# Opening of an eight-core mixer-block kernel: groups of four input chunks, the root first, and three weight tiles accumulated group by group

## The chip, the cores and the metric

One Trainium2 chip, eight cores, one launch. Each core works on one of the eight sequences of the batch by itself, with the same weights; the cores exchange nothing. The metric is the device time of the slowest core in microseconds. A core has TensorE (PE: matmuls; PEld: its weight loads), VectorE (DVE), ScalarE (ACT), GpSimd (POOL) and SyncE (SP); here the last two issue transfers.

## What is computed

One transformer-like block with adaLN conditioning. Only its beginning matters here:

```
cond = silu(c)
mod = (cond @ w_ada + b_ada)                     # 6 x 2048 columns
sh1, sc1, gt1, sh2, sc2, gt2 = split(mod, 6)
h = rmsnorm(x, norm1_w) * (1.0 + sc1) + sh1      # x: 2048 positions x 2048
x = x + gt1 * hybrid_mixer(h, ...)               # proj = h @ w_in, 8 HGRN2 heads, 4 GLA heads, gates, w_o
h = rmsnorm(x, norm2_w) * (1.0 + sc2) + sh2
x = x + gt2 * swiglu(h, w_ffn_in, w_ffn_out)
return rmsnorm(x, final_norm_w)
```

A GLA head (kind 'B') needs from `proj` two value tiles (v0, v1), a key tile k, a query tile q and two gate tiles (g0, g1), and a decay from a 16-wide low-rank projection of `h` (`gkl`) times `w_gk2`: `log_sigmoid(...)/16`, summed along the sequence inside chunks, with exponentials of the sum and of its negative.

## The kernel before

Features lie on the partitions: `x` and `h` of a core are 16 chunks of 128 features x positions. The 2048 positions are worked in two stages `s` of 1024 (two halves `hf` of 512 columns, a bank of PSUM each). A weight tile gives 128 output features: 16 matmuls of 128x512 per half (`pe_half`, L402), 32 per tile. Everything is ordered by hand with semaphores; each engine has one program.

**Tiles.** Weights go through a ring of 7 slots of 512 KB (`load`, L1575), issued by GpSimd in a fixed order, converted from 4-byte to 2-byte numbers under way. The load of tile i waits until the user of tile i-7 is done; GpSimd's queue is in order, so a blocked load blocks the ones behind it.

**The opening** (`tensor_program`, `scalar_program`, `vector_program`, before `pe_heads`). SyncE issues the 16 input chunks of stage 0 (`xall`, L1664). The modulation `cond @ w_ada` is worked in blocks of 512 columns, each of four parts (`pe_ada_part`, L473: four matmuls on one tile of `w_ada`); a block's row of 512 numbers is evicted by ScalarE (`act_row_pd`, L928), turned into four columns of 128 partitions by eight small matmuls (`pe_ada_turn`, L483), and added to the bias by VectorE (`dve_turn`, L1120). Blocks 0 to 3 are the shift of the first norm, 4 to 7 its scale; each gives the four columns of four chunks. Eight blocks, 32 parts, are done here in the order 0 to 7; after each block the squares of two input chunks (ScalarE, L1101; summed on TensorE by `pe_squares`, L464). Then: the root `rsA` (`act_rsqrt`, L791 and L793), `a1 = (1 + scale) * norm1_w` over all 16 columns at once (L1538), 16 scalings `xall[c] *= rsA` on VectorE (L1542), and the hidden chunks `hT[c] = xall[c]*a1[c] + shift[c]`, the even ones on ScalarE (L1106) as their scaling is done, the odd ones on VectorE (L1546) after all scalings.

**Head 0**, a GLA head, follows (`pe_heads`): it waits for all chunks, does the low-rank projection (`pe_gk_low`, L508, 32 narrow matmuls), and then slot by slot v0, (the gate's matmuls `w_gk2`, L523), v1, k, q, g0, g1, one half per slot, in the four banks 0 to 3 taken in turn (`pd_use`; `wait_pair_free` lets a pair of banks be written again when both its halves were read). ScalarE's program for the head has the same slots: v0 is evicted in slots 0 and 1 (L797), the gate's exponential and logarithm in slot 2 (L842, L846), then v1's first half; in slot 3 four exponentials of the running sum (`act_decays`, L867 and L869), which wait for VectorE's scans (L1179) and sums (L1160), then v1's second half. VectorE multiplies k's halves out of PSUM by the exponentials (slots 4 and 5, L1166) and q's in slots 6 and 7 (L1173). Thirteen further modulation blocks are put between the tiles of later heads.

Of the kernel before, what the change touches and what calls it, by code (L numbers as in the profile page):

```python
# [7 lines left out]
BF16 = mybir.dt.bfloat16  # L8
# [8 lines left out]
KB = 1024  # L17
# [98 lines left out]
def build_nc():  # L116
# [19 lines left out]
    with es:  # L136
# [179 lines left out]
        osem = [es.enter_context(nc.semaphore(f"output_stored_{i}")) for i in range(16)]  # L316
        csem = {k: es.enter_context(nc.semaphore(f"constant_landed_{k}")) for k in ('cm', 'm2', 'ident', 'smalls', 'wgk2', 'wgkl', 'm128')}

# [5 lines left out]
        def pair_of(u):  # L324
            return (u % 4) // 2

        def level(u):
            return 2 * (u // 4) + u % 2 + 1

        def pd_use(key):  # L330
# [3 lines left out]
            return u  # L334

        def pd_ap(key, n=512):
            c = (pd.at[key] % 4) * 512
            return PBb[:, c:c + n]

        def wait_product(e, key):  # L340
            u = pd.at[key]
            e.wait_ge(full_pd[pair_of(u)].h, level(u))

        def wait_evicted(e, key):
            u = pd.at[key]
            e.wait_ge(free_pd[pair_of(u)].h, level(u))

        def read_of(key):
            return free_pd[pair_of(pd.at[key])]

# [135 lines left out]
        def row_of(blk):  # L486
            return rowbuf[blk % 2 if blk < 8 else 0]

# [12 lines left out]
        def pe_gk_low(e, s):  # L501
            for hf in range(2):
                u = pd_use(('gkl', s, hf))
                p = pair_of(u)
                wait_pair_free(e, u)
                for kc in range(16):
                    j = kc % 4
                    ins = e.matmul(PBb[32 * j:32 * j + 32, (u % 4) * 512:(u % 4) * 512 + 512], wgkl[:, kc * 32:(kc + 1) * 32], H(hT[kc], hf),  # L508
                                   start=kc < 4, stop=kc >= 12)
                ins.then_inc(full_pd[p].h, full_pd[p].up(('gkl', s, hf)))  # L510
# [288 lines left out]
        def act_front_part(e, s, i, slot):  # L799
# [70 lines left out]

        def act_gk_low(e, s):
            wait_product(e, ('gkl', s, 0))
            wait_product(e, ('gkl', s, 1))
            key = ('gkl', s, 0)
            c = (pd.at[key] % 4) * 512
            e.activation(out=gkl, in_=PBb[:, c:c + 1024], func=AF.Copy).then_inc(read_of(key).h, read_of(key).up(by=2))

# [202 lines left out]
        def scalar_program(e):  # L1080
# [12 lines left out]
            e.wait_ge(act_small.h, act_small.n)  # L1093
            for blk in range(8):
                act_row_pd(e, blk)
                for c in (2 * blk, 2 * blk + 1):
# [6 lines left out]
            e.wait_ge(dve_mod.h, dve_mod.at('a1'))  # L1103
            for c in range(0, 16, 2):
                e.wait_ge(dve_x.h, dve_x.at(('a', c)))
                e.activation(out=hT[c], in_=xall[c], func=AF.Identity, bias=col(mod, c), scale=col(a1, c)).then_inc(  # L1106
                    act_h.h, act_h.up(('h', 0, c)))
            for s in range(NST):
# [414 lines left out]
        def vector_program(e):  # L1523
# [8 lines left out]
            e.tensor_tensor(out=fof, in0=lb, in1=fsc, op=ALU.add).then_inc(dve_small.h, dve_small.up('fof'))  # L1532
            for blk in range(8):
                dve_turn_pd(e, blk)
            dve_self(e, dve_small)
            wait_evicted(e, ('turn', 7))
            wait_evicted(e, ('turn', 6))
            e.scalar_tensor_tensor(out=a1, in0=mod[:, 16:32], scalar=1.0, in1=sm(SM_N1, 16), op0=ALU.add, op1=ALU.mult).then_inc(  # L1538
                dve_mod.h, dve_mod.up('a1'))
            e.wait_ge(act_norm.h, act_norm.at(('rsA',)))  # L1540
            for c in range(16):
                e.tensor_tensor(out=xall[c], in0=xall[c], in1=rsA, op=ALU.mult).then_inc(dve_x.h, dve_x.up(('a', c)))  # L1542
            dve_self(e, dve_mod)
            for c in range(1, 16, 2):
                e.wait_ge(dve_x.h, dve_x.at(('a', c)))
                e.tensor_scalar(out=hT[c], in0=xall[c], scalar1=col(a1, c), scalar2=col(mod, c), op0=ALU.mult, op1=ALU.add).then_inc(  # L1546
                    dve_h.h, dve_h.up(('h', 0, c)))
            e.wait_ge(csem['cm'], 16)
# [45 lines left out]
        def gpsimd_program(e):  # L1594
# [3 lines left out]
            e.dma_start(out=m128, in_=cst_d[:, 1664:2176]).then_inc(csem['m128'], 16)  # L1598
            for blk in range(8):
                load_ada(e, blk, full_pd[pair_of(pd.at[('ada', blk)])], ('ada', blk))  # L1600
            for s in range(NST):
                blk = 8
                for i, (kind, h) in enumerate(HEADS):
                    if kind == 'A':
                        tiles = (('q', h), ('f', 8 + h), ('v0', 16 + h), ('g0', 24 + h))
                    else:
                        tiles = (('v0', 40 + 2 * h), ('v1', 41 + 2 * h), ('k', 36 + h), ('q', 32 + h), ('g0', 48 + 2 * h), ('g1', 49 + 2 * h))
                    for n, (name, at) in enumerate(tiles):
                        load_tile(e, (name, s, i), w_in_d[at])
# [71 lines left out]
        def programs(pe, act, dve, pool, sp):  # L1681
# [3 lines left out]
            for b in banks.values():  # L1685
                b.n = 0
            norm2_at.clear()
            left.clear()
            through.clear()
# [82 lines left out]
```

## Time and profile before

| | us |
|---|---|
| median of 2 runs | 3770.28 (3769.62 to 3770.93) |
| profiled execution, its time | 3765.34 |
| its span on the slowest core (7) | 3764.3 |
| spans of the eight cores | 3741.0 to 3764.3 |
| TensorE busy | 3551.9 (94%) |
| VectorE, ScalarE, GpSimd busy | 1725.4, 958.2, 374.3 |
| transfers | 377.6 MB written, mean 100 GB/s |

All times of the trace are microseconds from the start of the span of core 7. A matmul's length in the trace includes its way through the array, so matmuls overlap, and a run of them is read from its start, its length and its count. "Idle before" names what ended the idle time of an engine. PEclk is the clock granted to TensorE as a share of 2.4 GHz. A DMA share of 1 means that all 16 DMA engines are busy.

### The profile page before, as it was taken

The page shows a single profiled execution, that of the slowest core. Times are in us where ns is not written, and L with a number is a line of the kernel's source. Part 1 is how long each engine was busy: PE and PEld are TensorE (multiplying, and loading weights), DVE is VectorE, ACT ScalarE, POOL GpSimd, SP SyncE. Part 2 cuts the span into 40 slices and gives each one's busy share as a digit, 9 for nine tenths or more (in the row PEclk, how much of TensorE's full clock was granted, in tenths as well). Part 3 has the DMA queues.
Part 4 walks back from the last instruction along what each step waited for, and adds up shares of the span by engine and source line. Part 5 has one row for each costly group of instructions (what it writes and reads, how often), then busy time and mean ns, then how long its engine had stood idle before and what let it go on. Part 6 is the DMA issues. An engine that isn't in the chain of part 4 may idle for free.

```text
span 3764.3 us, 50395 instructions; the slowest of 8 cores (3741.0 to 3764.3 us)
## 1 busy us (share of the span) xinstructions
PE 3551.9 (94%) x17840; PEld 1642.6 (44%) x17840; DVE 1725.4 (46%) x2645; ACT 958.2 (25%) x1385; POOL 374.3 (10%) x712
## 2 busy tenths in 40 slices
PE   2499999999999999999999999999999999999996
PEld 0244444444444444444444444544444444444442
DVE  0243544644425444353544565555524635354453
ACT  1344554411123112010133555521114101010011
POOL 1111111011100111001010000001100010101010
PEclk9999999999999999999999999999999999999998
DMA  9767677366754555545469344334483464554544
GB/s 202 117 101 117 119 124 129 54 104 100 148 122 85 108 105 102 89 81 82 88 138 183 63 67 68 63 65 84 85 176 62 85 90 84 79 90 74 89 78 112
DMA packets 114144, 377.61 MB, mean 100 GB/s; under 512 B 12784, under 2 KB 13296, under 8 KB 113904
## 3 DMA queue, kind: packets, MB, share of 16 engines
q0 software_dynamic: 101952, 331.82, 52.0%
q1 hardware_dynamic: 11952, 42.57, 3.8%
q8 instruction: 153, 2.51, 0.3%
q14 instruction: 87, 0.71, 0.1%
HBM read 672.56 MB, written 16.78 MB: 183 GB/s over the span
## 4 chain that ended last, share of the span: by engine, by line
PE 86%; DMA 8%; DVE 2%; issue 2%; ACT 1%; POOL 0%; DVEq 0%; POOLq 0%; ACTq 0%
PE PB L402 45%; PE PB L417 30%; PE PB L458 6%; DMA WR<-w_ada_l 4%; DMA WR<-w_fi_l 2%; DMA WR<-w_in_l 2%; PE PB L464 1%; PE PB L531 1%; PE PB L473 0%; PE PB L572 0%; DVE R L1296 0%; DVE R L1520 0%; PE PB L602 0%; PE PB L591 0%; PE PB L483 0%
## 5 line engine op out<-in xcount | busy, mean ns | idle before, releaser
L402 PE MATMUL PB<-R,WR 128*128 128x512 bf16 x8064 | 1801.0, 381 | 14.1 <-DVE CS L1120 9.0
L402 PEld LDWEIGHTS PB<-R,WR 128*128 128x128 bf16 x8064 | 783.9, 98 | 951.4 <-issue 44.6
L417 PE MATMUL PB<-R,WR 128*128 128x512 bf16 x3520 | 795.8, 379 | 0.0
L417 PE MATMUL PB<-R 128*128 128x512 bf16 x2640 | 607.3, 380 | 19.3 <-DVE R L1311 13.7
L417 PEld LDWEIGHTS PB<-R,WR 128*128 128x128 bf16 x3520 | 343.5, 98 | 415.4 <-issue 2.9
L417 PEld LDWEIGHTS PB<-R 128*128 128x128 bf16 x2640 | 257.1, 98 | 337.2 <-issue 31.7
L1511 DVE SCALAR_TENSOR_TENSOR R<-PB,CS,R 128x1024 f32<-128x1024 f32 x128 | 164.4, 1284 | 418.6 <-PE PB L402 418.6
L983 ACT ACTIVATE R<-PB 128x512 f32<-128x512 f32 x110 | 65.5, 596 | 685.9 <-PE PB L417 685.9
L458 PE MATMUL PB<-R,WR 128*128 128x512 bf16 x1024 | 226.4, 379 | 5.9 <-DVE R L1358 3.1
L1301 DVE TENSOR_TENSOR R<-PB,R 128x512 f32<-128x512 f32 x110 | 76.1, 692 | 276.8 <-PE PB L417 272.0
L797 ACT ACTIVATE R<-PB 128x512 bf16<-128x512 f32 (+1 forms) x204 | 121.3, 594 | 312.3 <-PE PB L402 311.8
L1575 POOL DMA_DIRECT2D WR<-w_fi_l x176 | 92.9, 531 | 998.8 <-PE PB L417 520.2
L1575 POOL DMA_DIRECT2D WR<-w_in_l x176 | 93.1, 530 | 882.8 <-PE PB L402 721.8
L1296 DVE TENSOR_TENSOR R<-WR 128x1024 bf16<-128x1024 bf16 x220 | 150.4, 684 | 59.8 <-DMA WR<-w_in_l 30.3
L1045 ACT ACTIVATE R<-PB 128x512 f32<-128x512 f32 x82 | 49.0, 597 | 443.9 <-DVE PB L1319 443.9
L458 PEld LDWEIGHTS PB<-R,WR 128*128 128x128 bf16 x1024 | 99.6, 98 | 128.2 <-issue 8.9
L1043 ACT ACTIVATE R<-PB 128x512 f32<-128x512 f32 x82 | 49.0, 597 | 373.6 <-PE PB L417 373.5
L1358 DVE TENSOR_TENSOR R<-PB,R 128x512 f32<-128x512 f32 x128 | 88.2, 691 | 116.8 <-PE PB L458 116.6
L473 PE MATMUL PB<-WR,CS 128*32 128x512 bf16 x384 | 39.3, 459 | 108.1 <-DMA WR<-w_ada_l 108.1
L1222 DVE SCALAR_TENSOR_TENSOR R<-R,PB 128x128 f32<-128x128 f32 (+1 forms) x320 | 119.6, 374 | 41.1 <-DVE R L1222 5.9
L1311 DVE TENSOR_TENSOR R<-PB,R 128x512 f32<-128x512 f32 x110 | 75.9, 690 | 128.6 <-PE PB L417 128.5
L1204 DVE TENSOR_TENSOR R<-PB,CS 128x512 bf16<-128x512 f32 x48 | 33.1, 689 | 217.3 <-PE PB L557 217.3
(127 smaller groups left out, 2452.2 us busy)
## 6 DMA issues: line engine op xcount, KB each, us to landing
WR<-w_in_l POOLq DMA_DIRECT2D x176, 512.0 KB, 6.1
WR<-w_fi_l POOLq DMA_DIRECT2D x176, 512.0 KB, 5.5
WR<-w_ada_l POOLq DMA_DIRECT2D x96, 512.0 KB, 15.0
WR<-w_fo_l POOLq DMA_DIRECT2D x128, 352.0 KB, 4.9
R<-xT SPq DMA_DIRECT2D x48, 512.0 KB, 31.5
WR<-w_o_l POOLq DMA_DIRECT2D x32, 512.0 KB, 15.8
WR<-xT POOLq DMA_DIRECT2D x32, 512.0 KB, 5.6
outT<-R SPq DMA_DIRECT2D x32, 512.0 KB, 6.9
```

The costliest lines, as they stand in the source:

```text
L402: ins = e.matmul(out, w[:, kc * 128:(kc + 1) * 128], H(chunks[kc], hf), start=(kc == 0), stop=(kc == nk - 1))
L417: ins = e.matmul(out, lhs[:, k * 128:(k + 1) * 128], rhs(k), start=first and k == 0, stop=k == 7, skip_group_check=not first)
L458: ins = e.matmul(bank(4 + hf), w[:, kc * 128:(kc + 1) * 128], H(chunks[kc], hf), start=(kc == 0), stop=(kc == 7))
L797: e.activation(out=out, in_=pd_ap(key), func=func, **kw).then_inc(read_of(key).h, read_of(key).up())
L983: e.activation(out=dst, in_=seven_bank(key, 0), func=AF.Copy).then_inc(act_seven.h, act_seven.up((key, 'p1')))
L1222: ins = e.scalar_tensor_tensor(out=state(ci + 1), in0=state(ci), scalar=col(S.ebl, c), in1=bank(bk)[:, sl * dv:(sl + 1) * dv], op0=ALU.mul ...
L1296: e.tensor_tensor(out=out, in0=x, in1=y, op=op).then_inc(dve_sum.h, dve_sum.up((key, name)))
L1301: e.tensor_tensor(out=X.U2[n % 2], in0=seven_bank(key, 1), in1=X.U2[n % 2], op=ALU.add).then_inc(dve_seven.h, dve_seven.up((key, 'u2')))
L1311: e.tensor_tensor(out=X.U3, in0=seven_bank(key, 3), in1=X.U3, op=ALU.add).then_inc(dve_seven.h, dve_seven.up((key, 'c22')))
L1358: e.tensor_tensor(out=dst, in0=bank(4 + hf), in1=dst, op=ALU.mult).then_inc(free[4 + hf].h, free[4 + hf].up())
L1511: e.scalar_tensor_tensor(out=xres[fc], in0=pd_ap(key, 1024), scalar=col(mod, 80 + fc), in1=xres[fc], op0=ALU.mult, op1=ALU.add).then_inc(r ...
L1575: e.dma_start(out=slot_ap(key, n, dt), in_=src).then_inc(wsem[i % NSLOT], 16)
```

## The change

- The blocks are done in the order `OPEN` = 4, 0, 5, 1, 6, 2, 7, 3, so that after each pair of blocks the scale and shift of four chunks are known. The rows accumulate in bank B_S (6) and are turned in bank B_O (7), one block at a time, instead of banks 0 to 3.
- The squares of all 16 chunks are taken in the first two blocks, two chunks after each part, and the root is computed right then.
- VectorE and ScalarE then work by groups g of four chunks: the turns of the group's two blocks, `a1` for four columns, four hidden chunks, and the scalings of the next group.
- Three tiles of head 0 (v0, v1, k) get space of their own (12 KB a partition that is free at this time) instead of ring slots. GpSimd issues them behind the second block's parts. TensorE adds four chunks to all three, both halves (24 matmuls), in the middle of the third, fifth and seventh block (`add_chunks`), and the last four behind the last turn. v0 and v1 use banks 0 to 3, k banks 4 and 5.
- Head 0 of stage 0 then only does the low-rank projection (banks 6 and 7, evicted in two halves behind v0), the gate, q, g0 and g1.

The diff, cut to what the prediction speaks of:

```diff
+OPEN = [4, 0, 5, 1, 6, 2, 7, 3]
+EARLY = ['v0', 'v1', 'k']
...
+        early = {name: r1(32 * KB + n * 4096, 2048, BF16) for n, name in enumerate(EARLY)}
...
@@ pe_front @@
-            pe_half(e, (name, s, i, hf), (name, s, i), hT, hf)
+            if s > 0 or i > 0 or name not in EARLY:
+                pe_half(e, (name, s, i, hf), (name, s, i), hT, hf)
...
@@ pe_heads @@
-            e.wait_ge(act_norm.h, act_norm.at(('rsA',) if s == 0 else ('rsG', s - 1)))
+            if s > 0:
+                e.wait_ge(act_norm.h, act_norm.at(('rsG', s - 1)))
             if s == 0:
-                e.wait_ge(act_h.h, act_h.at(('h', s, 14)))
-                e.wait_ge(dve_h.h, dve_h.at(('h', s, 15)))
...
@@ tensor_program @@
-            for blk in range(8):
-                pe_ada_pd(e, blk)
-                if blk > 0:
-                    pe_turn_pd(e, blk - 1)
-                for c in (2 * blk, 2 * blk + 1):
-                    e.wait_ge(act_sq.h, act_sq.at(('a', c)))
-                    pe_squares(e, sqA0[c % 2], B_T, ('a', c), c == 0, c == 15)
-            pe_turn_pd(e, 7)
+            def add_chunks(g):
+                for name in EARLY:
+                    for hf in range(2):
+                        key = (name, 0, 0, hf)
+                        if g == 0:
+                            e.wait_ge(csem[name], 16)
+                            if name == 'k':
+                                spare_use(B_T + hf, key)
+                                e.wait_ge(act_norm.h, act_norm.at(('rsA',)))
+                            else:
+                                wait_pair_free(e, pd_use(key))
+                        for c in range(4 * g, 4 * g + 4):
+                            if name == EARLY[0] and hf == 0:
+                                if c % 2 == 0:
+                                    e.wait_ge(act_h.h, act_h.at(('h', 0, c)))
+                                else:
+                                    e.wait_ge(dve_h.h, dve_h.at(('h', 0, c)))
+                            ins = e.matmul(pd_ap(key), early[name][:, c * 128:(c + 1) * 128], H(hT[c], hf), start=c == 0, stop=c == 15)
...
+            for n, blk in enumerate(OPEN):
+                bank_use(B_S, ('ada', blk))
+                wait_bank_free(e, B_S)
+                for kq in range(4):
+                    pe_ada_part(e, blk, kq, B_S * 512, full[B_S], ('ada', blk))
+                    if kq == 0 and n > 0:
+                        turn(n - 1)
+                    if kq == 1 and n >= 2 and n % 2 == 0:
+                        add_chunks(n // 2 - 1)
+                    if n < 2:
+                        for c in (8 * n + 2 * kq, 8 * n + 2 * kq + 1):
+                            e.wait_ge(act_sq.h, act_sq.at(('a', c)))
+                            pe_squares(e, sqA0[c % 2], B_T, ('a', c), c == 0, c == 15)
+            turn(7)
+            add_chunks(3)
...
@@ act_front_part, kind B @@
-                if i == 0 and slot == 0 and s == 0:
-                    act_gk_low(e, 0)
                 if slot in (0, 1):
                     act_evict(e, ('v0', s, i, hf), H(S.V[0], hf), AF.Copy)
+                    if i == 0 and slot == 1 and s == 0:
+                        act_gk_low(e, 0)
...
@@ scalar_program @@
+            for n in range(2):
+                for c in range(8 * n, 8 * n + 8):
+                    if c >= 2:
+                        e.wait_ge(pe_sq.h, pe_sq.at(('a', c - 2)))
+                    e.wait_ge(xsem[c], 16)
+                    e.activation(out=sqA0[c % 2], in_=xall[c], func=AF.Square).then_inc(act_sq.h, act_sq.up(('a', c)))
+                row(n)
             e.wait_ge(pe_sq.h, pe_sq.at(('a', 15)))
             act_rsqrt(e, rsA, pq, D, ('rsA',))
+            for g in range(4):
+                e.wait_ge(dve_mod.h, dve_mod.at(('a1', g)))
+                for c in range(4 * g, 4 * g + 4, 2):
+                    e.wait_ge(dve_x.h, dve_x.at(('a', c)))
+                    e.activation(out=hT[c], in_=xall[c], func=AF.Identity, bias=col(mod, c), scale=col(a1, c)).then_inc(
+                        act_h.h, act_h.up(('h', 0, c)))
+                if g < 3:
+                    row(2 * g + 2)
+                    row(2 * g + 3)
...
@@ vector_program @@
+            turn(0)
+            for g in range(4):
+                if g == 0:
+                    e.wait_ge(act_norm.h, act_norm.at(('rsA',)))
+                    for c in range(4):
+                        scaled(c)
+                else:
+                    turn(2 * g)
+                turn(2 * g + 1)
...
+                for c in (4 * g + 1, 4 * g + 3):
+                    e.wait_ge(dve_x.h, dve_x.at(('a', c)))
+                    e.tensor_scalar(out=hT[c], in0=xall[c], scalar1=col(a1, c), scalar2=col(mod, c), op0=ALU.mult, op1=ALU.add).then_inc(
+                        dve_h.h, dve_h.up(('h', 0, c)))
+                for c in range(4 * g + 4, min(4 * g + 8, 16)):
+                    scaled(c)
...
@@ gpsimd_program @@
-            for blk in range(8):
-                load_ada(e, blk, full_pd[pair_of(pd.at[('ada', blk)])], ('ada', blk))
+            for n, blk in enumerate(OPEN):
+                load_ada(e, blk, full[B_S], ('ada', blk))
+                if n == 1:
+                    for name, at in (('v0', 40), ('v1', 41), ('k', 36)):
+                        e.dma_start(out=early[name], in_=w_in_d[at]).then_inc(csem[name], 16)
```

## Rows read from the trace of the kernel before

**Rows 1.** the page: the span, and TensorE's busy tenths in 40 slices
```profile
span 3764.3 us, 50395 instructions; the slowest of 8 cores (3741.0 to 3764.3 us)
...
PE   2499999999999999999999999999999999999996
```

**Rows 2.** busy us by stretch: PE, PEld, DVE, ACT, POOL, clock, DMA share, GB/s
```profile
...
86.00:106.00 20.00, 7.49 (x40) 2.86 (x36) 0.16 (x1) 2.49 (x3) 3.70 (x7) 1.00 1.04 173
...
143.00:175.00 32.00, 5.87 (x24) 4.14 (x24) 24.44 (x27) 15.77 (x14) 0.53 (x1) 1.00 0.46 81
175.00:302.00 127.00, 126.29 (x769) 62.22 (x770) 48.48 (x98) 57.94 (x86) 13.43 (x26) 1.00 0.62 92
```

**Rows 3.** waits from 0 to 170 us: us in total, times, longest
```profile
...
PE PB L473 <- DMA WR<-w_ada_l: 98.0, 27, 22.6
```

**Rows 4.** timeline of head 0: start us, length, engine, line, work, idle before
```profile
...
186.07 1.88 PE L523 MATMUL PB<-R,CS 128*128 128x512 f32 x4
...
187.79 24.34 PE L402 MATMUL PB<-R,WR 128*128 128x512 bf16 x112
...
194.96 0.60 ACT L797 ACTIVATE R<-PB 128x512 bf16<-128x512 f32 x1 [0.43 <-PE PB L402]
```

**Rows 5.** timeline: first, 14th, 20th and last of 32 modulation parts, first release
```profile
...
22.60 0.62 PE L473 MATMUL PB<-WR,CS 128*32 128x512 bf16 x4 [22.60 <-DMA WR<-w_ada_l]
23.78 0.53 POOL L1575 DMA_DIRECT2D WR<-w_ada_l  x1 [16.29 <-PE PB L473]
...
87.72 0.62 PE L473 MATMUL PB<-WR,CS 128*32 128x512 bf16 x4 [1.61 <-DMA WR<-w_ada_l]
...
106.55 0.62 PE L473 MATMUL PB<-WR,CS 128*32 128x512 bf16 x4 [2.63 <-DMA WR<-w_ada_l]
...
143.04 0.62 PE L473 MATMUL PB<-WR,CS 128*32 128x512 bf16 x4 [2.59 <-DMA WR<-w_ada_l]
```

**Rows 6.** DMA queues (q0 GpSimd's, q1 SP's): 60 to 70, then 84 to 86 us
```profile
...
q0 software_dynamic: 285, 1.03, 64.3%
q1 hardware_dynamic: 285, 1.04, 36.4%
...
q1 hardware_dynamic: 13, 0.03, 4.5%
```

**Rows 7.** timeline from the last modulation part to the low-rank gate
```profile
...
143.76 0.60 ACT L928 ACTIVATE R<-PB 128x512 f32<-128x512 f32 x1 [10.06 <-PE PB L473]
...
147.20 1.70 PE L483 MATMUL PB<-CS,R 128*128 128x1 f32 x8
147.49 1.28 ACT L791 ACT_TABLE_LOAD   x1 [1.24 <-PE PB L464]
...
149.35 0.17 DVE L1538 SCALAR_TENSOR_TENSOR CS<-CS 128x16 f32<-128x16 f32 x1 [0.18 <-DVE CS L1120]
149.90 1.06 ACT L793 ACTIVATE R<-R 128x1024 f32<-128x1024 f32 x1
151.06 18.26 DVE L1542 TENSOR_TENSOR R<-R 128x1024 f32<-128x1024 f32 x16 [1.53 <-ACT R L793]
152.38 1.24 ACT L1106 ACTIVATE R<-R,CS 128x1024 bf16<-128x1024 f32 x1 [1.42 <-DVE R L1542]
...
169.23 5.87 DVE L1546 TENSOR_SCALAR R<-R,CS 128x1024 bf16<-128x1024 f32 x8
...
175.67 3.56 PE L508 MATMUL PB<-R,CS 128*32 128x512 bf16 x32 [26.76 <-DVE R L1546]
```

**Rows 8.** matmuls after idleness; lengths (ns min/median/max) in the opening and later
```profile
...
306.24 6.53 PE L402 MATMUL PB<-R,WR 128*128 128x512 bf16 x16 [3.22 <-DVE CS L1120]
...
L464 PE MATMUL PB<-R,CS x32: 582/608/634, 41.2 to 146.8; 128*128 128x512 bf16 x32
...
L402 PE MATMUL PB<-R,WR x411: 376/379/390, 195.8 to 299.3; 128*128 128x512 bf16 x137
```

**Rows 9.** tiles issued into an idle queue, 186 to 206 us: time to landing
```profile
...
DMA to landing us min/median/max: 5.9/5.9/6.6
```

More of the change, by code:

```diff
@@ L334, in pd_use, with spare_use @@
             return u
+        spare = {}
+        def spare_use(b, key):
+            spare[key] = b
+            bank_use(b, key)
         def pd_ap(key, n=512):
-            c = (pd.at[key] % 4) * 512
+            c = (spare[key] if key in spare else pd.at[key] % 4) * 512
             return PBb[:, c:c + n]
         def wait_product(e, key):
-            u = pd.at[key]
-            e.wait_ge(full_pd[pair_of(u)].h, level(u))
-        def wait_evicted(e, key):
-            u = pd.at[key]
-            e.wait_ge(free_pd[pair_of(u)].h, level(u))
+            if key in spare:
+                e.wait_ge(full[spare[key]].h, banks[spare[key]].at[key])
+            else:
+                u = pd.at[key]
+                e.wait_ge(full_pd[pair_of(u)].h, level(u))
+        def wait_evicted(e, key):
+            if key in spare:
+                wait_bank_read(e, spare[key], key)
+            else:
+                u = pd.at[key]
+                e.wait_ge(free_pd[pair_of(u)].h, level(u))
         def read_of(key):
-            return free_pd[pair_of(pd.at[key])]
+            return free[spare[key]] if key in spare else free_pd[pair_of(pd.at[key])]
         def bank_use(b, key):
@@ L502, in pe_gk_low @@
             for hf in range(2):
-                u = pd_use(('gkl', s, hf))
-                p = pair_of(u)
-                wait_pair_free(e, u)
+                key = ('gkl', s, hf)
+                if s == 0:
+                    b = B_S + hf
+                    spare_use(b, key)
+                    wait_bank_free(e, b)
+                    done = full[b]
+                else:
+                    u = pd_use(key)
+                    b = u % 4
+                    wait_pair_free(e, u)
+                    done = full_pd[pair_of(u)]
                 for kc in range(16):
                     j = kc % 4
-                    ins = e.matmul(PBb[32 * j:32 * j + 32, (u % 4) * 512:(u % 4) * 512 + 512], wgkl[:, kc * 32:(kc + 1) * 32], H(hT[kc], hf),
+                    ins = e.matmul(PBb[32 * j:32 * j + 32, b * 512:b * 512 + 512], wgkl[:, kc * 32:(kc + 1) * 32], H(hT[kc], hf),
                                    start=kc < 4, stop=kc >= 12)
-                ins.then_inc(full_pd[p].h, full_pd[p].up(('gkl', s, hf)))
+                ins.then_inc(done.h, done.up(key))
         def pe_front(e, s, i, slot):
@@ L773, in tensor_program, with turn @@
             e.wait_ge(act_small.h, act_small.at('cond'))
-            for blk in range(8):
-                pe_ada_pd(e, blk)
-                if blk > 0:
-                    pe_turn_pd(e, blk - 1)
-                for c in (2 * blk, 2 * blk + 1):
-                    e.wait_ge(act_sq.h, act_sq.at(('a', c)))
-                    pe_squares(e, sqA0[c % 2], B_T, ('a', c), c == 0, c == 15)
-            pe_turn_pd(e, 7)
+            def turn(n):
+                blk = OPEN[n]
+                bank_use(B_O, ('turn', blk))
+                wait_bank_free(e, B_O)
+                wait_bank_read(e, B_S, ('ada', blk))
+                pe_ada_turn(e, blk, bank(B_O), full[B_O], ('turn', blk))
@@ new lines, in add_chunks @@
+            def add_chunks(g):
[7 more added lines that the diff above has]
+                                e.wait_ge(act_norm.h, act_norm.at(('rsA',)))
+                            else:
+                                wait_pair_free(e, pd_use(key))
[3 more added lines that the diff above has]
+                                    e.wait_ge(act_h.h, act_h.at(('h', 0, c)))
+                                else:
+                                    e.wait_ge(dve_h.h, dve_h.at(('h', 0, c)))
+                            ins = e.matmul(pd_ap(key), early[name][:, c * 128:(c + 1) * 128], H(hT[c], hf), start=c == 0, stop=c == 15)
+                        if g == 3:
+                            done = full[B_T + hf] if name == 'k' else full_pd[pair_of(pd.at[key])]
+                            ins.then_inc(done.h, done.up(key))
@@ L871, in act_gk_low @@
         def act_gk_low(e, s):
+            if s == 0:
+                for hf in range(2):
+                    act_evict(e, ('gkl', s, hf), H(gkl, hf), AF.Copy)
+                return
             wait_product(e, ('gkl', s, 0))
@@ L874, in act_gk_low @@
             key = ('gkl', s, 0)
-            c = (pd.at[key] % 4) * 512
-            e.activation(out=gkl, in_=PBb[:, c:c + 1024], func=AF.Copy).then_inc(read_of(key).h, read_of(key).up(by=2))
+            e.activation(out=gkl, in_=pd_ap(key, 1024), func=AF.Copy).then_inc(read_of(key).h, read_of(key).up(by=2))
         def act_step(e, s, i, step):
@@ L1093, in scalar_program, with row @@
             e.wait_ge(act_small.h, act_small.n)
-            for blk in range(8):
-                act_row_pd(e, blk)
-                for c in (2 * blk, 2 * blk + 1):
+            def row(n):
+                blk = OPEN[n]
+                e.wait_ge(full[B_S].h, full[B_S].at(('ada', blk)))
+                e.activation(out=row_of(blk), in_=bank(B_S), func=AF.Copy).then_inc(free[B_S].h, free[B_S].up())
+            for n in range(2):
+                for c in range(8 * n, 8 * n + 8):
                     if c >= 2:
@@ L1532, in vector_program @@
             e.tensor_tensor(out=fof, in0=lb, in1=fsc, op=ALU.add).then_inc(dve_small.h, dve_small.up('fof'))
[L1533 to L1540, printed above, removed]
@@ L1541, in vector_program, with turn @@
-            for c in range(16):
-                e.tensor_tensor(out=xall[c], in0=xall[c], in1=rsA, op=ALU.mult).then_inc(dve_x.h, dve_x.up(('a', c)))
[L1543 to L1547, printed above, removed]
+            def turn(n):
+                blk = OPEN[n]
+                e.wait_ge(full[B_O].h, full[B_O].at(('turn', blk)))
+                dve_turn(e, blk, bank(B_O)[:, 0:4], free[B_O])
@@ new lines, in scaled @@
+            def scaled(c):
+                e.tensor_tensor(out=xall[c], in0=xall[c], in1=rsA, op=ALU.mult).then_inc(dve_x.h, dve_x.up(('a', c)))
+            turn(0)
[4 more added lines that the diff above has]
+                        scaled(c)
+                else:
+                    turn(2 * g)
+                turn(2 * g + 1)
+                wait_bank_read(e, B_O, ('turn', OPEN[2 * g + 1]))
+                e.scalar_tensor_tensor(out=a1[:, 4 * g:4 * g + 4], in0=mod[:, 16 + 4 * g:20 + 4 * g], scalar=1.0, in1=sm(SM_N1 + 4 * g, 4),
+                                       op0=ALU.add, op1=ALU.mult).then_inc(dve_mod.h, dve_mod.up(('a1', g)))
+                dve_self(e, dve_mod)
+                for c in (4 * g + 1, 4 * g + 3):
[4 more added lines that the diff above has]
+                    scaled(c)
@@ L1608, in gpsimd_program @@
                     for n, (name, at) in enumerate(tiles):
+                        if s == 0 and i == 0 and name in EARLY:
+                            continue
                         load_tile(e, (name, s, i), w_in_d[at])
@@ L1687, in programs @@
             norm2_at.clear()
+            spare.clear()
             left.clear()
```

10 lines of the change are left out of this document (2 added, 8 removed).

## The prediction

> **What bounds the kernel now.** I read the page first: in slices 2 to 39 of 40 TensorE is busy nine tenths of the time or more [rows 1]. Only the opening, the first slice and most of the second, is different. So I asked for busy times by stage [rows 2]: from 86 to 143 us the DMA engines are full (share 1.04) and TensorE works 7.49 of 20 us; from 143 to 175 us both starve (DMA 0.46, TensorE 5.87 of 32) while VectorE works 24.44; from 175 us TensorE works without a gap. The waits say that the matmuls of L473 stood 98.0 us in 27 waits on `w_ada` tiles [rows 3]. So the opening is first bound by transfers, then by a serial stretch of norm, scaling and hidden tiles, then by TensorE, which stays the bound. What the change must move is the time at which TensorE has the same work behind it. I measure at the first `q` matmul of head 0: in the old kernel the run of 112 matmuls from 187.79 us takes 24.34 us, 0.217 us each, and 64 of them (v1, k, both halves) come before q: 187.79 + 13.9 = **201.7 us** [rows 4].
>
> **The stream of transfers.** (Parts are counted from 1, input chunks from 0.) The last of the 32 modulation parts starts on TensorE at 143.04 us, the 14th at 87.72 us: 55.3 us for 18 tiles, 3.07 us a tile, with the engines full [rows 2, 5]. The change puts three `w_in` tiles between the 8th and the 9th part, on their own space, where the old kernel fetched them after the 32nd. Bytes are the same, but the last part comes 3 x 3.07 = 9.2 us later: 152.2 us, if the queue never runs dry.
>
> **Does it run dry?** This is the new wait. Part n+7 is only issued when part n is consumed (7 slots), and GpSimd issues in order, so whatever blocks TensorE blocks the refill. The first new block: part 9 (the first of the third block) stands behind the squares of all 16 input chunks, since all squares are now in the first two blocks. The input queue moves as many packets as the other one (285 each in ten us) and its last packets lie in 84 to 86 us (0.03 MB) [rows 6], so chunk 15 lands at about 85.5 us. By then no part is late: parts up to 8 wait at most for chunk 13, two chunks earlier, and the three early tiles take three old places, so part 9 lands where the old 12th did, two tiles before the 14th: 87.72 - 6.1 = 81.6 us. Then, on ScalarE and TensorE: square 1.0, two squares' matmuls and their signal 1.1, root from table load to end 3.5 (147.49 to 150.96) [rows 7]: 91.3. VectorE: four scalings at 18.26/16 = 1.14 us, 4.6: 96.0; the turn's sum and `a1` 0.7 (in the old run 0.62 from the last turn's end at 148.90 to the end of `a1` at 149.52): 96.7; hidden chunk 0 on ScalarE 1.24, chunk 2 the same: 99.2. TensorE consumed part 10 meanwhile and can only now finish the first group of 24 matmuls. It has been mostly idle, and in the opening a 512-column matmul reads 608 ns where later it reads 379 [rows 8]; at the lower level 16 of them took 6.53 us, 0.41 each, against 0.217 [rows 4, 8]. I take 8 of the last 20 at the lower level and 12 at the upper: 3.3 + 2.6, with the chunks' own four and the signals about 6.9, so part 11 starts at 106.1 and its tile is released 1.2 us later (22.60 to 23.78) [rows 5]: the issue of the 18th part comes at 107.3. What was in flight then ends with the 17th part. It takes the place of the old 20th, which started at 106.55 us [rows 5]. So the queue is dry. Issued into an idle queue a tile lands after 5.9 us at the least [rows 9]: 113.2 instead of 106.5 + 3.1 = 109.6, a slip of **3.6 us**. Bounds: if TensorE is at the upper level throughout the group, or the fast engines hide it, 0; if all 20 are at the lower level, 6.3.
> Later groups don't run dry: at group 1 (about 118 to 127 us) eight tiles are in flight, 24 us of work, for a stall of 11; groups 2 (138 to 148) is the same. So the last part starts at 152.2 + 3.6 = **L = 155.8 us** (152.2 to 158.5).
> The Trainium skill (DMA: Bandwidth & Descriptors, Anatomy of one DMA) gives a DMA about 2.0 us of fixed cost beside its bytes. The row's 5.9 less 3.07 is 2.8, so the trace asks for more; by the page the slip would be about 2.8 us and L 155.0.
>
> **From the last part to q.** In the old kernel this is 201.7 - 143.0 = 58.7 us: turn, root, 16 scalings (18.26), 8 hidden chunks (5.87), low-rank gate 3.56, v0, gate, v1, k [rows 4, 7]. In the new one only the last quarter stands behind L:
> - part, signal, row eviction, as 143.04 to 143.76 + 0.60: 1.4. Turn (8 small matmuls; the old last one took 1.70, and some 0.2 go to its first weights): 3.3. Sum, `a1`: 4.0 [rows 7].
> - ScalarE makes chunks 12 and 14, 1.24 each: 6.5; VectorE's two (5.87/8 = 0.73 each) lie beside. Their scalings are done before.
> - 24 matmuls, of which four wait for chunks: 7.5 when the first tile's half has all four, then 20 more, 6 at 0.41 and 14 at 0.217: 5.5. At L + 13.0 v0, v1 and k are complete.
> - low-rank gate: 3.56 us for 32 in the old run, right after an idle of 26.76 us [rows 7], so at the lower level; here TensorE has just worked, half of it, 1.8 to 1.9: L + 14.9. Its second half's eviction: L + 15.7.
> - **A new wait.** The gate's matmuls (L523), exponentials, logs, scans, sums and four exponentials were hidden under v1 and k, on which TensorE worked meanwhile. That cover is gone: q's bank pair is v1's, and ScalarE evicts v1's second half only behind the four exponentials of slot 3. In the old run that is from 186.07 to 194.96 + 0.1 [rows 4]: 9.1 us from the gate's matmul. So q starts at L + 24.8. TensorE is idle for some 7 us of them.
> - after 3.22 us of idleness the granted clock had fallen in the old run and 16 matmuls took 6.53 instead of about 3.6 [rows 8]. I charge 2.9 us here once. Bounds 0 and 2.9 (both halves slow would be 5.8).
> New q: 155.8 + 24.8 + 2.9 = 183.5 us, in old terms. The gain is 201.7 - 183.5 = **18.2 us**. Its three parts: the stretch behind the last part shortens by 31.0, the stream gives back 9.2 + 3.6.
> Edits at nothing: the swapped order of blocks (same 32 parts), banks 4 to 7 for turns and k (all are read before the heads ask for them; VectorE reads k behind the same exponentials as before), two half evictions for one (0.6 each for 1.02; the second counts above), four `a1` of four columns for one of sixteen (0.17 each, hidden under the stream but for the last). Behind q the loads keep their distance of seven; q, g0, g1 and the next q lie loaded at L + 12, and until 302 us TensorE has 126.29 of 127 us [rows 2], so the shift should be kept.
>
> **The sum.** The profiled execution spans 3764.3 us [rows 1] and took 3765.3; 18.2 less is 3747.1. The two runs shown have a median of 3770.3, 0.13% above, so I forecast 3770.3 - 18.2 = 3752.1 us. 2% is 75 us, about what a measurement of this kernel can tell from no change; the whole opening before q holds only 201.7 us.
>
> **Rivals.**
> 1. No dry queue and no fallen clock: L = 152.2, q at + 24.8 or a little less. For it: seven tiles of 3.07 us are 21.5 us of cover, nearly what group 0 takes. Gain 24.7 to 26: about 3745 us.
> 2. The gain is hidden anyway: TensorE comes to the heads 18 us earlier, but waits later for tiles or for the gate chain of heads 0 and 1, which has little lead over it. Against it: DMA share 0.62 from 175 to 302 us [rows 2]. Gain 0 to 8: 3766 us.
> 3. Slower. Part 9 waits for input chunk 15. Were the input later, nothing could be refilled, and each us behind costs one: the refill is already dry at its price of 3.6. To eat 18.2 us chunk 15 must land after 85.5 + 18.2 = 103.7 us; at 110 the time is 3777. Against it: the queues share packet by packet [rows 6], and ten tiles waiting in the other queue instead of seven don't change that.
> VectorE's hidden chunks read one input and take 0.73 us where the two-input scaling takes 1.14 on the same elements [rows 7], and in the old run all came after the modulation tiles were issued. The Trainium skill (SBUF — State Buffer, SBUF: two separate sides) says that VectorE in such a faster mode locks GpSimd out of writing descriptors. That speaks against mixing them with the issues; by it one refill at the dry point would be later by one such instruction, under 1 us, and elsewhere seven tiles hide it. No row of the old trace shows it.
>
> **Numbers.** Forecast case (gain 12 to 23) 0.62; rival 1 0.17; rival 2 0.12; rival 3 0.04; something outside these 0.05. Range: above, the lower bounds of the gain (L at 158.5, 5.8 for the clock: 12.6) and 3 us of difference between runs, 3761, and one more for a part of rival 2: 3762; below, rival 1 at 26 with 2 us between runs: 3742. Faster by over 2%: 0.01, within 0.97, slower 0.02.
>
> **What would show it.** Right: first matmul of the last modulation part near 156 us, DMA share under 1 for 3 us around 107 us, TensorE idle 7 us before the first q matmul, q near 181 us with the granted clock at half for its first matmuls, and the same work from there to the end. Wrong: chunk 15 after 90 us; the last part before 153 or after 159; no idle time ahead of q; or a difference between the spans that is not the difference at q.

## The result, and the profile after

The changed kernel took 3752.5 us (median of 11 runs). Several runs of either kernel were disturbed (one before took 4395 us), so the ratio is of undisturbed ones: **0.995, 95% interval 0.9938 to 0.9963**, which on 3770.3 us is 18.9 us less (14 to 23). The profiled execution took 3749.2 us. Its page:

```profile
span 3748.2 us, 50428 instructions; the slowest of 8 cores (3727.0 to 3748.2 us)
...
PE   2599999999999999999999999999999999999996
```

The span is 16.1 us under that of [rows 1]; the mean of the eight cores' spans fell by 13.8, from 3754.0 to 3740.2. Busy times by stretch on core 3, columns as in [rows 2]:

```profile
86.00:96.00 10.00, 4.16 (x19) 2.14 (x18) 2.29 (x3) 4.91 (x5) 1.06 (x2) 1.00 0.90 163
96.00:103.00 7.00, 2.65 (x6) 0.86 (x7) 6.71 (x10) 2.38 (x2) 0.00 (x0) 1.00 0.59 107
103.00:110.00 7.00, 6.04 (x31) 2.20 (x29) 1.94 (x2) 0.60 (x1) 0.82 (x2) 1.00 0.03 5
110.00:120.00 10.00, 7.39 (x46) 4.09 (x43) 4.46 (x8) 2.98 (x3) 3.42 (x7) 0.62 0.99 147
120.00:150.00 30.00, 19.02 (x91) 8.30 (x89) 8.67 (x11) 3.58 (x4) 4.37 (x8) 0.67 1.04 169
```

Where [rows 2] had a share of 1.04, the DMA engines now do almost nothing for seven microseconds (0.03 from 103 to 110 us) and were short of work before that (0.90, 0.59). After 120 us they are full again. The timeline of the same core: parts 9 and 10, the issue they release, group 0, the next issue, and then the last part up to q (it answers to [rows 5] and [rows 4]):

```profile
89.99 0.62 PE L489 MATMUL PB<-WR,CS 128*32 128x512 bf16 x4
...
93.50 0.53 POOL L1659 DMA_DIRECT2D WR<-w_ada_l  x1 [1.81 <-PE PB L489]
...
100.23 8.06 PE L822 MATMUL PB<-R 128*128 128x512 bf16 x24 [7.28 <-ACT R L1175]
...
109.18 1.05 POOL L1659 DMA_DIRECT2D WR<-w_ada_l  x2 [15.14 <-PE PB L489]
...
160.25 0.62 PE L489 MATMUL PB<-WR,CS 128*32 128x512 bf16 x4 [3.02 <-DMA WR<-w_ada_l]
...
165.62 7.80 PE L822 MATMUL PB<-R 128*128 128x512 bf16 x24 [2.08 <-ACT R L1175]
...
173.35 1.91 PE L532 MATMUL PB<-R,CS 128*32 128x512 bf16 x32
...
176.11 1.95 PE L547 MATMUL PB<-R,CS 128*128 128x512 f32 x4 [0.85 <-ACT R L857]
...
184.55 0.58 ACT L857 ACTIVATE R<-PB 128x512 bf16<-128x512 f32 x1
...
185.38 13.19 PE L418 MATMUL PB<-R,WR 128*128 128x512 bf16 x48 [7.31 <-ACT R L857]
```

GpSimd issues nothing for 15.14 us. q stands 7.31 us until v1's second half is evicted (the ScalarE line at 184.55), and q's 48 matmuls then take 0.275 us each against 0.217. For q's first 3 us the lengths of L418 (ns, min/median/max) are those of the lower level, 1.2 GHz; compare [rows 8]:

```profile
L418 PE MATMUL PB<-R,WR x8: 583/631/631, 185.4 to 188.3; 128*128 128x512 bf16 x8
```

The cores differ by some microseconds, so from here each run is given as the mean over its eight cores: "last part" is the start of the 32nd part, "q" that of head 0's q matmuls, "worth" is q plus what its 48 matmuls take beyond 0.217 us each, so that less is better. "Inputs end" is the start of the last packet of SyncE's queue, which brings the input chunks.

| run (profiled execution) | inputs end | last part | q | us per q matmul | worth | ratio to before (95%) |
|---|---|---|---|---|---|---|
| before | 85.8 | 143.1 | 201.9 | 0.217 | 201.9 | 1 |
| the change | 86.9 | 159.4 | 184.6 | 0.269 | 187.1 | 0.995 (0.9938 to 0.9963) |
| e1_late_groups | 89.0 | 156.3 | 181.7 | 0.269 | 184.2 | 0.9945 (0.993 to 0.996) |
| e2_v1_first | 88.4 | 161.5 | 179.1 | 0.219 | 179.2 | 0.9932 (0.9917 to 0.9947) |
| e3_no_early | 85.5 | 148.1 | 181.7 | 0.218 | 181.7 | 0.9939 (0.9919 to 0.9959) |
| e5_spread_late_v1 | 86.8 | 154.7 | 171.9 | 0.219 | 172.0 | **0.9919 (0.9895 to 0.9944)** |
| e6_spread_late | 86.4 | 153.9 | 178.9 | 0.263 | 181.1 | |
| e7_spread_no_early | 86.3 | 147.2 | 180.8 | 0.218 | 180.8 | 0.9944 (0.9921 to 0.9966) |
| e8_filler | 86.7 | 159.5 | 184.6 | 0.220 | 184.7 | |
| e10_deep | 88.4 | 155.2 | 180.4 | 0.269 | 182.9 | 0.9946 (0.9924 to 0.9968) |
| e11_all | 88.7 | 155.7 | 173.2 | 0.219 | 173.3 | |
| e12_deep_no_early | 87.4 | 144.9 | 178.4 | 0.218 | 178.4 | 0.9937 (0.9907 to 0.9968) |

The intervals of the ratios are as wide as the differences between most of these runs, so the traces decide between the theories, and the ratios only say that the versions keep a gain.

The traces have a limit too. The change, e1, e2 and e8 have the same code up to group 0, at about 99 us, and still their inputs end at 86.9, 89.0, 88.4 and 86.7 us, and by 86 us GpSimd's queue had moved 8.51, 8.23, 8.23 and 8.63 MB (means of the cores). So single executions lie about 2 us apart before any edit acts: e2's last part comes 2.1 us behind that of the change, on the same code. A difference of 2 us in "last part" or "q" is not shown by one execution each, and runs are best compared where the inputs ended alike.

### The profile page after: what moved, and what is told of

Same layout as the page of the kernel before. It is cut to its first block, busy times and chain, and to the rows that moved or that the text cites. A ratio compares the mean times of both kernels' runs of the same rounds, so it can differ in the third digit from the quotient of the medians.

```text
span 3748.2 us, 50428 instructions; the slowest of 8 cores (3727.0 to 3748.2 us)
## 1 busy us (share of the span) xinstructions
PE 3555.3 (95%) x17840; PEld 1641.0 (44%) x17840; DVE 1725.9 (46%) x2648; ACT 961.0 (26%) x1386; POOL 374.6 (10%) x712
## 4 chain that ended last, share of the span: by engine, by line
PE 87%; DMA 6%; DVE 2%; issue 2%; ACT 1%; another core or an unknown queue 1%; POOL 0%; SPq 0%; DVEq 0%; ACTq 0%; POOLq 0%
PE PB L418 44%; PE PB L433 32%; PE PB L474 6%; DMA WR<-w_ada_l 2%; DMA R<-xT 1%; DMA WR<-w_fi_l 1%; DMA WR<-w_in_l 1%; PE PB L480 1%; PE PB L556 1%; DVE R L1592 1%; PE PB L489 0%; PE PB L597 0%; PE PB L822 0%; PE PB L627 0%
## 5 line engine op out<-in xcount | busy, mean ns | idle before, releaser
L418 PE MATMUL PB<-R,WR 128*128 128x512 bf16 x7968 | 1781.9, 381 | 21.3 <-DVE CS L1192 8.7
L418 PEld LDWEIGHTS PB<-R,WR 128*128 128x128 bf16 x7968 | 774.8, 98 | 948.7 <-issue 54.0
L1659 POOL DMA_DIRECT2D WR<-w_fo_l x128 | 67.7, 531 | 524.4 <-PE PB L418 254.1
```

The costliest lines, as they stand in the source:

```text
L418: ins = e.matmul(out, w[:, kc * 128:(kc + 1) * 128], H(chunks[kc], hf), start=(kc == 0), stop=(kc == nk - 1))
L1659: e.dma_start(out=slot_ap(key, n, dt), in_=src).then_inc(wsem[i % NSLOT], 16)
```

## Experiments

All are edits of the changed kernel. Two questions: why was the last part later than forecast, and what is each piece of the stretch behind it worth?

**1. Groups later.** Two more parts are consumed before group 0.

```diff
-                    if kq == 1 and n >= 2 and n % 2 == 0:
+                    if kq == 3 and n >= 2 and n % 2 == 0:
                         add_chunks(n // 2 - 1)
```

> One edit to the changed kernel: each group of 24 matmuls stands behind the fourth part of its block, not behind the second, so that two more parts are consumed, and two more tiles issued, before TensorE waits for group 0. Theory A (the refill blocked behind group 0 lets the queue run dry, and the DMA engines lose all of that time together): no DMA share under 0.1 for more than 3 us around 100 to 110 us, the last part starts some 5 to 6 us earlier than 159.4 (mean over the cores), at 153 to 155, and q with it, at 178 to 180; time 5 us under the changed kernel. Theory B (tiles come slower beside bursts of matmuls, or the input tiles take more): the last part stays at 158 or later and the time is the same.

Measured: last part 156.3, 3.1 us earlier and not 5 to 6; but the inputs of this execution ended 2.1 us later than the change's. Against e2, where they ended nearly as late (88.4), it is 5.2 us. On core 3 the gap did not close but moved and shrank:

```profile
103.00:110.00 7.00, 6.99 (x22) 2.72 (x22) 3.59 (x4) 0.34 (x1) 0.00 (x0) 1.00 0.94 142
110.00:120.00 10.00, 6.09 (x53) 3.00 (x52) 5.12 (x8) 3.57 (x4) 4.17 (x8) 0.73 0.69 101
```

So the blocked refill was part of the slip; whether it was all of it stayed open.

**2. v1 first.**

```diff
 # head 0 of stage 0, ScalarE, slot 1
+                        for f in range(2):
+                            act_evict(e, ('v1', s, i, f), H(S.V[1], f), AF.Copy)
                         act_gk_low(e, 0)
```

> One edit to the changed kernel: in head 0 of the first stage ScalarE evicts both halves of v1 right behind v0's, ahead of the low-rank tile and so ahead of the gate's exponentials. Theory A (q waits only for v1's second eviction, which stands behind the four exponentials): TensorE's idle stretch of 7.3 us before q falls to under 1 us, q starts 7 to 8 us earlier (177 instead of 184.6), its matmuls run at the upper level from the first or nearly so (0.22 us each instead of 0.27, another 2.7 us); in all 9 to 10 us faster than the changed kernel if the work behind q keeps it. Theory B (the gate chain is needed anyway a little later, by q's eviction or g1): q starts earlier but TensorE then stands before g1 or the next head, and the gain is under 4 us.

Measured on core 3, from the gate's matmuls to q:

```profile
174.60 1.96 PE L547 MATMUL PB<-R,CS 128*128 128x512 f32 x4 [0.85 <-ACT R L857]
176.39 10.52 PE L418 MATMUL PB<-R,WR 128*128 128x512 bf16 x48
```

No idle time is left and q runs at the upper level. From the last part to q it is 17.6 us instead of 25.2. In this execution the last part was itself 2 us late, as the inputs were, and still the worth of q is 7.9 us less, and the mean of the cores' spans fell by 8.0 us, from 3740.2 to 3732.2. Theory A holds; the work behind q did not ask for the gate chain sooner.

**3. No early tiles.**

```diff
-EARLY = ['v0', 'v1', 'k']
+EARLY = []
 # gpsimd_program: no early loads; pe_heads waits for the last chunks; ScalarE takes the low-rank tile ahead of v0
```

> Part of the change undone: groups of chunks, block order and early root stay, but v0, v1 and k come through the ring after the 32 parts and are worked after the last chunk, as before the change. Theory A (the three early tiles cost 9.2 us of the stream and take away the work that hid the gate chain): the last part starts at 159.4 - 9.2 = 150 us, q at the last part + 33 us = 183, at the upper level; against 184.6 + 2.7 for the low level in the changed kernel this is 4 us faster. Theory B (the accumulation of the early tiles is where the gain is): q at 190 or later, 3 us or more slower than the changed kernel.

Measured: last part 148.1, q 181.7 at the upper level, its worth 5.4 us under the change's. v1 and k cover the gate chain again, with no gap from 155.35 us on (core 7):

```profile
155.35 3.60 PE L532 MATMUL PB<-R,CS 128*32 128x512 bf16 x32 [3.73 <-ACT R L1177]
158.89 7.08 PE L418 MATMUL PB<-R,WR 128*128 128x512 bf16 x32
165.81 1.88 PE L547 MATMUL PB<-R,CS 128*128 128x512 f32 x4
167.52 24.34 PE L418 MATMUL PB<-R,WR 128*128 128x512 bf16 x112
```

The accumulation of three tiles, the change's largest piece, cost 5.4 us by these two traces (4.7 by the mean of the spans, 3735.5 against 3740.2). The gain, 201.9 - 181.7 = 20.2 us at q without it, comes from the early root and the groups, which no run here separates.

**4. Squares by arrival, later groups, v1 first; and the same without the last.** Each chunk's squares now stand behind the part during which it lands, so that parts 5 to 8 wait less for input chunks and the refill goes on.

```diff
+SQUARES = [[0], [1], [2, 3], [4, 5], [6, 7], [8], [9], [10], [11, 12, 13], [14], [15]]
-                    if n < 2:
-                        for c in (8 * n + 2 * kq, 8 * n + 2 * kq + 1):
+                    if 4 * n + kq < len(SQUARES):
+                        for c in SQUARES[4 * n + kq]:
```

> Three edits to the changed kernel together: the squares stand behind the part after which their input chunk lands (parts 1 to 11, instead of two behind each of the first eight), each group stands behind the fourth part of its block, and v1 is evicted ahead of the gate's exponentials. Theory A (refill blocked, and the wait for v1's eviction): four more tiles are in flight when TensorE waits for group 0, the DMA share stays near 1 from 86 to 150 us, the last part starts at 152 to 154, q 17.5 us later at 170 to 172 and at the upper level; 187.3 - 171 = 16 us faster than the changed kernel, near 3736. Theory B (the opening's gain is not kept behind q, or tiles come slower once more are in flight): the last part after 156, or the span falls by less than half of what q gains.

> As the last, without the earlier eviction of v1: squares by arrival and later groups only. Theory A: last part at 152 to 154, which is 5 to 7 us under the changed kernel's 159.4; q 25.2 us behind it with 7.3 us of idleness and the low level, near 178.5. Theory B (slower tiles, not an empty queue): the last part stays behind 156 though the DMA share shows no gap.

Measured: 154.7 and 153.9 for the last part. With v1 first, the worth of q is 172.0, 15.1 us under the change's, and the mean of the cores' spans fell by 17.2 us, to 3723.0. By the traces this version beats both kernels; the intervals of its ratio and the change's overlap by 0.0006. Core 3 still shows a gap (0.29 from 103 to 110 us), shorter than the change's:

```profile
96.00:103.00 7.00, 2.26 (x6) 0.73 (x7) 6.71 (x10) 2.86 (x3) 0.00 (x0) 1.00 0.90 156
103.00:110.00 7.00, 7.00 (x32) 3.05 (x30) 2.33 (x3) 0.00 (x0) 0.18 (x1) 1.00 0.29 57
```

**5. The same squares without early tiles.**

> No early tiles (v0, v1, k through the ring and worked behind the last chunk), and the squares by arrival. With the queue kept full the last part should start at 143 to 145 as before the change (148.1 without the edit to the squares), and q 33.6 us behind it, at 177 to 178, at the upper level. If the early tiles are worth anything once the queue is full, it is the difference to the run that has them, v1 first and no gap (170 to 172): 6 us. If the input tiles alone set the opening, the last part stays near 148.

A miss: the last part came at 147.2, not at 143 to 145. Without early tiles TensorE reaches the third block sooner, and its fourth block waits for a row that ScalarE evicts only behind the hidden chunks; the share was 0.26 from 96 to 103 us on core 3. The queue was not full, so this run did not answer its question (experiment 9 comes nearer).

**6. Work in the idle time.**

```diff
 # head 0 of stage 0, TensorE, behind the gate's matmuls
+                for k in range(32):
+                    e.matmul(bank(B_S), early['v0'][:, 0:128], H(hT[k % 16], k // 16), start=True, stop=True)
```

> The changed kernel with 32 matmuls added in head 0 behind the gate's two, on old data into a bank that nobody reads, so that TensorE works while q waits for v1's eviction; nothing else changes. Theory A (the low level of q's first matmuls comes from the idleness): q starts where it did (9.3 us behind the gate's matmuls), and its 48 matmuls take 10.5 us instead of 13.0, 0.22 us each. Theory B (the level follows something else, such as the load of the other cores or of the die): they take 0.27 each as before.

```profile
175.19 1.96 PE L547 MATMUL PB<-R,CS 128*128 128x512 f32 x4 [0.85 <-ACT R L860]
176.98 7.07 PE L551 MATMUL PB<-R 128*128 128x512 bf16 x32
184.45 10.52 PE L418 MATMUL PB<-R,WR 128*128 128x512 bf16 x48 [0.40 <-ACT R L860]
```

q starts where it did and its 48 matmuls take 10.52 us instead of 13.19: the low level comes from the idleness. The two terms, the wait and the level, are now apart: 7.3 and 2.5 us.

**7. A deeper queue and nothing else.** Order and groups stay, TensorE blocks as long as before.

```diff
+        direct = {('ada', OPEN[3], kq): r1(44 * KB + kq * 4096, 2048, BF16) for kq in range(4)}
 # load_ada and pe_ada_part: these four are issued without a slot, with semaphores of their own
```

> The changed kernel with one edit: parts 13 to 16 get 16 KB a partition of their own (free at this time), are issued in order without waiting for a slot, and the ring's seven slots go on with part 17. Order of work, groups and squares are those of the changed kernel, so TensorE blocks as long as before; only four more tiles are in flight when it does. Theory A (the slip is an empty queue and nothing else): DMA share near 1 from 86 to 120 us instead of 0.03 from 103 to 110, the last part at 152 to 153 instead of 159.4, q 25.2 us behind it at 177.5, low level as before; 7 us less. Theory B (the block itself delays the last part, or tiles come slower): the last part at 156 or later with a full queue.

```profile
96.00:103.00 7.00, 1.47 (x4) 0.49 (x5) 6.71 (x10) 2.37 (x2) 0.00 (x0) 1.00 1.02 170
103.00:110.00 7.00, 6.61 (x30) 2.35 (x28) 3.12 (x3) 0.28 (x1) 0.05 (x1) 1.00 1.02 162
```

The gap is gone on core 3 and the last part comes at 155.2, 4.2 us earlier, with the order untouched: the empty queue did cost time. But 155.2 is not 152.3, and the 2.9 us between them are no measure of a full queue. First, a second gap opened behind group 1. On core 3 the share from 120 to 150 us is below the change's 1.04:

```profile
120.00:150.00 30.00, 22.29 (x113) 9.91 (x112) 9.60 (x13) 4.17 (x5) 5.81 (x11) 0.72 0.97 153
```

Within it the share is 0.66 from 125 to 130 us (0.68 on the mean of the cores, where the change has 1.04). Second, the inputs of this execution ended at 88.4 us. Against e2, whose inputs ended at the same time and whose code is the change's up to the last part, the last part is 161.5 - 155.2 = 6.3 us earlier. So the empty queue cost 4.2 to 6.3 of the 7.1 us; the rest, 0.8 to 2.9 us, is about what executions differ by.

**8. Everything together.**

> The last edit together with squares by arrival, later groups and v1's earlier eviction. With a queue that is never empty the stream alone sets the last part: 143.1 + 3 x 3.07 = 152.3 us, q 17.2 us behind it at 169.5, at the upper level; 2 us less than without the four tiles of their own (171.9), near 3734 us. If the last part stays at 154 or later, the stream itself is slower than the old one per tile.

Last part 155.7, no better than with the gap (154.7), and q 173.2 instead of 169.5. By 150 us GpSimd's queue had moved 19.57 MB before the change on core 3 and 18.81 MB here, 0.76 MB or 1.45 tiles less, although the share was 1.02 or more from 60 us on. More than half of this was missing at 86 us. The queue from 0 to 86 us on core 3, before the change and here:

```profile
q0 software_dynamic: 2800, 8.56, 61.2%
```

```profile
q0 software_dynamic: 2674, 8.10, 58.6%
```

The inputs, too, ended at 88.7 instead of 85.8 us. e1, whose edit acts only from group 0 on, was as slow by then (8.23 MB on the mean, here 8.21, before 8.63). So a stream this slow needs no deeper queue, and the 3.4 us over 152.3 are little more than the 3 us by which the inputs were late. Whether this version beats e5 is not shown, nor what makes one execution slower than another.

**9. A deeper queue without early tiles.**

> No early tiles (v0, v1, k through the ring, worked behind the last chunk), squares by arrival, and four parts with room of their own as before, so that the queue should be full through the opening. This asks what the accumulation of the three tiles is worth once nothing else is in its way: in the run with them, v1 first and a full queue q starts at 173.2 us (mean). Theory A (three tiles out of the stream give 9.2 us back, and 16.4 us of TensorE work stand behind the last part instead): the last part at 155.7 - 9.2 = 146.5, q 33.6 us later at 180.1, at the upper level: early tiles worth 6.9 us. Theory B (the opening is set by the input tiles and the root, not by the stream): the last part stays at 148 or later and q at 181.5 or later.

Last part 144.9, 10.8 us earlier than in experiment 8, q 178.4. The queue was not quite full here (share 0.79 from 103 to 110 us on the mean of the cores). With v1 first and a deeper queue the early tiles are worth 178.4 - 173.3 = 5.1 us (6.4 against e5), about as much as they cost in the change as it stands. The inputs ended 1.3 us earlier here than in experiment 8, so the sign is shown and the size is known to some 2 us.

## Why the prediction was right or wrong

The time lay in the range, 0.4 us from the forecast, and most of the steps were right, but that nearness is luck: at q the sum gave 18.2 us, and the traces give 201.9 - 187.1 = 14.8. One of its own signs of being wrong came true, a last part after 159 (159.4).

- **The bound, and that the shift is kept: right.** The spans fell by 13.8 us on the mean of the cores, q by 14.8. Rival 2 has no support.
- **Three tiles in the stream, 9.2 us: the right mechanism.** With and without them it is 159.4 - 148.1 = 11.3 us and 155.7 - 144.9 = 10.8. In the first pair both queues ran short, in the second the inputs ended 1.3 us apart, so it is not shown that 9.2 is too small.
- **The slip of 3.6 us: the step that failed.** It was 159.4 - 152.3 = 7.1, above even its bound of 6.3. The step said that the work in flight ends with the 17th part, in the place of the old 20th, at 106.5. That took a landing for the end of a tile's transfer on all sixteen DMA engines. A tile lands when the last engine is through; by then the others are well ahead. On core 3 after the change, GpSimd's queue from 100 to 104 us and from 104 to 110:

```profile
q0 software_dynamic: 43, 0.14, 17.5%
```

```profile
q0 software_dynamic: 5, 0.02, 1.4%
```

That is the work of 2.8 of 16 engines and then of less than one; the last packet began at 105.1 us. When the 17th part was issued, at 93.5 us, 1.27 MB were left to move, 2.4 tiles, and not the 13.0 us or 4.2 tiles that lie between 93.5 and 106.5. The queue from 0 to 103 us on core 3, before and after:

```profile
q0 software_dynamic: 3611, 11.51, 68.2%
```

```profile
q0 software_dynamic: 3445, 10.88, 63.4%
```

Less 0.42 MB of constants, 11.09 MB are 21.2 tiles of 0.524 MB, while the 19th had only just been consumed. 10.88 MB are 19.9 tiles of the 20 issued (17 parts and the three). But for a few packets the queue was empty at 103 us, and most engines had stood since 100, while the step let them work until 106.5. The sign of this stood in [rows 2]: from 143 to 175 us at 81 GB/s 2.6 MB were moved, 4.9 tiles, with seven not yet consumed. Cover is 4.9 tiles, 15 us, and not 7 tiles, 21.5 us. Of the 7.1 us the empty queue took 4.2 to 6.3 (experiment 7); the rest stays open: it is about what executions differ by. Later groups did not empty it, as said (1.04 from 120 to 150 us). The refill itself came at 109.18 instead of 107.3, since input chunk 15 was squared at 87.84 and not at 85.5. (Two sums of the step are off by a little: 85.5 + 1.0 + 1.1 + 3.5 is 91.1 and not 91.3, and 20 matmuls at the lower level instead of 8 add 2.3 us to 3.6, which is 5.9 and not 6.3.)
- **From the last part to q, 24.8 us: right (25.2),** and with it the new wait for v1's eviction: 7.3 us, which experiment 2 removed. **The low level, 2.9: right (2.5),** and experiment 6 shows its cause.
- **Rival 1** (no dry queue, level kept) was wrong on both halves. **Rival 3** did not decide the sign, though its mechanism was there: input chunk 15 was squared 2.3 us later than forecast and the refill came 1.9 us later. Of this 0.9 us is between the two executions on the same core (last input packet at 86.4 and 87.3 us on core 3).
- **Two rules of the Trainium skill.** By the Trainium skill (DMA: Bandwidth & Descriptors, Anatomy of one DMA) the slip would have been smaller still, 2.8: the fixed cost of one DMA was not the term that mattered. The other, of the Trainium skill (SBUF — State Buffer, SBUF: two separate sides), is that VectorE can keep GpSimd from writing descriptors. On core 3 two issues behind group 0 fell beside VectorE's hidden chunks: one at 116.42 us took 0.54 us, one at 142.50 us took 0.68, where 0.53 is usual, so 0.15 us at most; the refill at 109.18 was beside none.
- **What the prediction did not ask:** which part of the change brings the gain. Its own terms held the answer. The early tiles take 3 x 7 us of matmuls from behind the last part, leave a last group of 7.8 us there, and give back 9.2 us of stream, 7.3 us of an idle TensorE and 2.5 us at the low level: 21.2 - 7.8 against 19.0 is a loss of 5.6 us, near the 5.4 of experiment 3. On top of it the groups of 24 delay the refill.

## What to carry to other kernels

Moving matmuls into a time that transfers bound is worth only what is left after the transfers that move with them, and after the wait that they used to cover; look at which chain becomes bare (here the gate's), and put the evictions that free banks ahead of it. Count the cover of a queue in bytes still to move, not in tiles not yet landed. Before two traces are compared, look whether they agree in the stretch that the edit can't touch. In an opening with slots, order the work of TensorE by the time at which data land, so that a late input does not hold back the refill of another stream.

## What the runs showed of the hardware

- The DMA engines run far apart within one queue: on core 3 before the change the bytes moved by 103 us were 21.2 tiles with 19 landed, and on core 7 a queue of seven tiles held work for 4.9.
- Executions of the same code differ in how fast data come: inputs ended between 86.7 and 89.0 us in four executions with the same code up to 99 us, at a DMA share of 1.02 in each from 60 to 86 us (mean of the cores). The share alone does not tell the rate.
- The granted clock in the windows reads 1.00 up to 110 us, though 512-column matmuls there last 607 ns (median of L489), close to the 631 ns at 0.50 later (first q matmuls); the lengths tell the level, not that column.
